# Residual sums at two block boundaries of a transformer kernel: TensorE column groups and norms by expansion

### What is the reference?

```python
def rms_norm(x, g):
    xf = x.astype(jnp.float32)
    y = xf * lax.rsqrt(jnp.mean(xf * xf, axis=-1, keepdims=True) + EPS)
    return (y * g.astype(jnp.float32)).astype(x.dtype)

# first_block, end of layer l
x_new = x + gt[:, None] * rms_norm(out, norm_post[l])
# first_block, begin of layer l + 1
h = rms_norm(x, norm_pre[l]) * (1.0 + sc[:, None]) + sh[:, None]
z = h @ w_in[l]
# second_block, begin
proj = rms_norm_2(x, g_mix[i]) @ w_in[i]
```

### Which lines change?

The mean of the squares of the new `x` is no longer taken from the new `x`. With `b` the gated branch output, `r` the factor of the first norm and `E` the mean square of the old `x`, the new one is `E + 2 r mean(x b) + r² mean(b b)`. ScalarE now writes `b` ahead of its square; VectorE makes `x b` and `b b` for each `wout` tile; TensorE adds the three rows over all eight tiles, in three groups of 32 columns of its array. GpSimd's sums at both boundaries are gone. The three rows are turned, so that tokens lie on partitions, both factors are computed on 128x4 (or 128x2) elements, and two matmuls with a broadcast column and the identity spread each factor again into a PSUM bank. VectorE then goes through the rows with four operations for each: scale `b`, add to `x`, make the high half's source, make the low half. `E` of the first input is computed at the start of the kernel. At the second boundary TensorE goes through the first four tiles in the order in which rows come (`QUAD`). In layer 1 the queries are rotated right away, ahead of the `v` tiles, attention waits for the rotation of the keys, and `dve_trig` has moved to the gate tiles. Parts of the filter work (`pe_taps`, `pe_spec`, `dve_kern`) are moved along with this.

```diff
-POOLED = (("out", 0), ("out", 1), "g_ffn")
+POOLED = ("g_ffn",)
...
+    def norm_rows(self, j, n):
+        return self.by_half(self.tmp[:, j % 2, 0:n], n), self.both_halves(4 + j % 2, 1, n), self.both_halves(2 + j % 2, 1, n)
...
+    def pe_norm_sum(self, l, j, n):
+        pe = self.pe
+        for q, src in enumerate(self.norm_rows(j, n)):
+            pe.wait_ge(*self.at(("sq", "xb", "bb")[q], ("out", l), j))
+            m = pe.matmul(self.by_half(self.M[0][32 * q:32 * q + 32, 0:n], n), self.c["mean_all"][:, 0:32], src, start=(j == 0), stop=(j == KT - 1), tile_position=(0, 32 * q))
+        m.then_inc(*self.mark("pe_sum", "summed", ("out", l), j))
+
+    def pe_norm_turn(self, l, n):
+        self.pe.wait_ge(*self.at("norm_rows", l))
+        for i in range(n // P):
+            m = self.pe.transpose(self.M[0][:, 96 * i:96 * i + 96], self.tmp[0:96, 2, i * P:(i + 1) * P], self.ident[0:96, 0:96])
+        m.then_inc(*self.mark("pe_norm", "norm_cols", l))
+
+    def pe_norm_spread(self, l, s, i):
...
+        for e in range(2):
+            r = self.norm_r[:, 4 * i + 2 * s + e:4 * i + 2 * s + e + 1]
+            m = pe.matmul(self.spread_bank(i)[:, e * P:(e + 1) * P], r.broadcast_to([P, P]), self.ident, start=True, stop=True)
...
     def pe_cross(self):
-        for k in range(KT):
-            self.pe_cross_sum(0, k)
+        self.pe_norm_turn(0, ALL)
+        self.pe_spec(1, 0, 1)
+        for r in range(2):
+            self.pe_norm_spread(0, 0, r)
         self.pe_cross_queries(queries)
         for i, side in CROSS_KEYS:
             self.pe_cross_keys(keys[i], side, (i, side) == (0, 1))
+        self.pe_spec(1, 1, 2)
...
             if o:
-                self.pe_sum(("out", l), o - 1, n)
+                self.pe_norm_sum(l, o - 1, n)
...
-        self.pe.wait_ge(*self.at("rstd", ("out", l)))
-        for k in range(KT):
-            self.pe_sum(("res", l), k, n)
+        self.pe_norm_turn(1, TOK)
+        for r in range(2):
+            self.pe_norm_spread(1, 0, r)
...
+    def dve_branch(self, l, j, n):
...
+        v.tensor_tensor(xb, out, self.by_half(self.x[:, j, 0:n], n), ALU.mult).then_inc(*self.mark("dve_norm", "xb", ("out", l), j))
+        v.tensor_tensor(bb, out, out, ALU.mult).then_inc(*self.mark("dve_norm", "bb", ("out", l), j))
...
+    def dve_norm_factors(self, l, n):
...
+        v.reciprocal(r, r).then_inc(*self.mark("dve_norm", "norm_r", l, 0))
...
+        self.own(v.tensor_tensor(t, self.norm_cols(2, n), r, ALU.mult))
+        self.own(v.scalar_tensor_tensor(t, self.norm_cols(1, n), 2.0, t, ALU.mult, ALU.add))
+        self.own(v.tensor_tensor(t, t, r, ALU.mult))
+        for c in range(w):
+            m = v.tensor_scalar(e[:, c:c + 1], t[:, c:c + 1], e[:, c:c + 1], EPS, ALU.add, ALU.max)
+        m.then_inc(*self.mark("dve_norm", "energy", l))
+        v.wait_ge(*self.at("root_new", l))
+        v.reciprocal(r2, r2).then_inc(*self.mark("dve_norm", "norm_r", l, 1))
...
+    def dve_last_rows(self):
...
+        self.dve_norm_factors(1, TOK)
+        v.wait_ge(*self.at("spread_r", 1, 0, 0))
+        for k in range(KT + 2):
+            if k < KT:
+                self.dve_scaled(1, 0, k)
+            if k == 1:
+                v.wait_ge(*self.at("spread_r", 1, 0, 1))
+            if 1 <= k <= KT:
+                self.dve_last_sum(k - 1)
+            if k < KT:
+                self.dve_new(1, 0, k)
+            if k >= 2:
+                self.dve_last_lo(k - 2)
...
     def dve_block1(self, l):
         if l:
+            self.dve_rope(1, 4, 8)
             self.dve_tiles(6, split=False)
             self.dve_tiles(2)
-            self.dve_trig(0, 0)
+            self.dve_rope(1, 0, 2)
             self.dve_tiles(1)
-            self.dve_trig(0, 1)
+            self.dve_kern(1, 1, 2)
+            self.dve_rope(1, 2, 4)
+            self.dve_tiles(3)
...
+        if l:
+            for n_tiles, i, part in ((8, 0, 0), (2, 0, 1), (8, 1, 0), (2, 1, 1)):
+                self.dve_tiles(n_tiles)
+                self.dve_trig(i, part)
```

More of the change, by code:

```diff
@@ L329, in memory @@
         self.modA = sb("modA", [P, KT, 2])
+        self.energy = sb("energy", [P, 4])
+        self.norm_r = sb("norm_r", [P, 8])
+        self.norm_t = sb("norm_t", [P, 4])
         self.subg = [sb(f"sub_gain{l}", [P, 1]) for l in range(DEPTH)]
@@ L661, in pe_taps @@
         pe.wait_ge(*self.landed(f"hy_w3{l}"))
[L662 to L666, removed]
+        for i in some:
+            part, t = divmod(i, 2)
+            if l == 0 and i == 3:
+                pe.wait_ge(*self.at("root", "x0", 1))
+            if l and i == 3:
+                pe.wait_ge(*self.at("tap_out", l, 0))
+            pe.matmul(self.tap_bank(l, i)[:, :], hid[:, t::2], self.hy_w3[:, part * BR:(part + 1) * BR], start=True, stop=True).then_inc(*self.mark("pe_filter", "taps_mm", l, i))
     def tap_bank(self, l, i):
-        return self.M[i if l else (i + 1) % 4]
+        return self.M[1 + i % 3 if l else (i + 1) % 4]
     def tap_rows(self, l):
@@ L960, in pe_block1, with pe_last_quad @@
             if l == 0 and o == 4:
[L961 to L964, removed]
+                self.pe_taps(1, range(3))
+            if l == 0 and o == 5:
+                self.pe_taps(1, range(3, 4))
         if l == 0:
             self.pe_tap_norm(1)
-            self.pe_spec(1)
+        self.pe_norm_sum(l, KT - 1, n)
+        if l == 0:
             self.pe_cross()
             return
-        self.pe.wait_ge(*self.at("rstd", ("out", l)))
-        for k in range(KT):
-            self.pe_sum(("res", l), k, n)
+        self.pe_norm_turn(1, TOK)
+        for r in range(2):
+            self.pe_norm_spread(1, 0, r)
+    def pe_last_quad(self):
+        pe, n = self.pe, 0
+        tiles = self.tiles[self.pe_next:self.pe_next + 4]
+        for i, k in QUAD:
+            T = tiles[i]
+            s, c = T.t % SPLIT, slice(k * P, (k + 1) * P)
+            if k == 0:
+                pe.wait_ge(*self.at("tile_lo", T.t))
+                self.pe_bank(T.use)
+            if k == n:
+                pe.wait_ge(*self.at("hn", "g_mix", k))
+                n += 1
+            m = self.three(self.G[T.use % 4][:, 0:TOK], self.whi[:, s, c], self.wlo[:, s, c], self.hi(k, 0), self.lo(k, 0), k == 0, k == KT - 1)
+            if k == KT - 1:
+                m.then_inc(*self.mark("tile_used", "used", T.t))
+        self.pe_next += 4
     def pe_head(self, n):
@@ L1078, in pe_block2 @@
         b = self.M[1]
[L1079 to L1084, removed]
+        self.pe_last_quad()
+        self.pe_tiles(1)
+        for n in range(2):
+            self.pe_head(n)
         self.pe_tiles(4)
@@ L1489, in act_hn, with act_norm, act_cross_h @@
             self.act.activation(self.hi(k, 0), self.tmp[:, (0, 1, 3, 4)[k % 4], 0:TOK], ACT.Copy).then_inc(*self.mark("act_half", "hn_hi", gain, k))
[L1491 to L1496, removed]
     def act_cross_root(self, stage, s):
         self.act.activation(self.tmp[:, 2, self.half(s)], self.M[0][:, self.half(s)], ACT.Sqrt, bias=self.c["eps"]).then_inc(*self.mark("act_root", "root", stage, s))
-    def act_cross_h(self, s):
-        for k in range(KT):
+    def act_norm(self, l, n):
+        act = self.act
+        act.wait_ge(*self.at("summed", ("out", l), KT - 1))
+        act.activation(self.tmp[0:96, 2, 0:n], self.M[0][0:96, 0:n], ACT.Copy).then_inc(*self.mark("act_root", "norm_rows", l))
+        act.wait_ge(*self.at("norm_cols", l))
+        act.activation(self.norm_r[:, 0:n // P], self.norm_cols(0, n), ACT.Sqrt, bias=self.c["eps"]).then_inc(*self.mark("act_root", "root_out", l))
+        act.wait_ge(*self.at("energy", l))
+        act.activation(self.norm_r[:, 4:4 + n // P], self.energy[:, 0:n // P], ACT.Sqrt, bias=self.c["zero"]).then_inc(*self.mark("act_root", "root_new", l))
+    def act_cross_h(self, s, a, b):
+        for k in range(a, b):
             self.act.wait_ge(*self.at("h_sum", 1, s, k))
@@ L1534, in act_block1 @@
             self.act_tiles(1, split=False)
+            self.act_tiles(3)
+            self.act_kern(1, 1)
             self.act_tiles(4)
[L1536 to L1539, removed]
         else:
@@ L1565, in act_block1 @@
             return
[L1566 to L1569, removed]
+        self.act_hi()
+        self.act_norm(1, TOK)
     def act_pair(self, which, z):
@@ L1784, in dve_tile @@
                 self.dve_half("g_ffn", j - 1, 1)
+        elif kind == "wout":
+            if j:
+                self.dve_branch(l, j - 1, n)
         elif kind == "ffg":
@@ L1865, in dve_hidden, with dve_taps @@
         self.dve_sine(arg, k).then_inc(*self.mark("dve_filter", "hid_arg", l, s))
-    def dve_taps(self, l):
+    def dve_taps(self, l, some=(2, 0, 1, 3)):
         v, a = self.dve, self.tap_rows(l)[0]
         v.wait_ge(*self.landed(f"hy_decay{l}"))
-        for i in (2, 0, 1, 3):
+        for i in some:
             v.wait_ge(*self.at("taps_mm", l, i))
@@ L1874, in dve_taps @@
                 self.own(m)
```

(119 more changed lines are left out.)

149 lines of the change are left out of this document (74 added, 75 removed).

### What does the profiler show before the change?

One profiled execution on the slowest core, in us unless ns is written; L12 is line 12 of the kernel. 1 busy time (PEld: TensorE's weight loads), 2 busy tenths in 40 slices (PEclk: granted clock), 3 DMA queues, 4 the chain that ended last, 5 costly groups with the idle time before them and its releaser, 6 DMA issues.

```text
span 1431.0 us, 20879 instructions
## 1 busy us (share of the span) xinstructions
PE 1374.4 (96%) x8316; PEld 1162.7 (81%) x8316; DVE 936.4 (65%) x1688; ACT 686.8 (48%) x1190; POOL 41.6 (3%) x50
## 2 busy tenths in 40 slices
PE   6999999999999999989999999988999999999998
PEld 3676677778888887669789899987889989888878
DVE  6564664876333434398876787657877777888556
ACT  5434554134322232545455454455556746666445
POOL 0000000000000000200000000010000002000001
PEclk9999999999999999999999999998999999999999
DMA  9431351254322233513234455544543345555552
GB/s 366 169 103 59 139 197 48 71 176 144 103 90 101 91 106 104 193 59 104 88 119 133 155 174 191 180 163 137 191 133 119 104 149 175 192 191 192 198 170 74
DMA packets 57937, 202.21 MB, mean 141 GB/s; under 512 B 6288, under 2 KB 9680, under 8 KB 57840
## 3 DMA queue, kind: packets, MB, share of 16 engines
q1 hardware_dynamic: 55712, 194.27, 40.1%
q0 software_dynamic: 1760, 6.12, 1.3%
q10 hardware_dynamic: 368, 0.48, 0.1%
HBM read 199.80 MB, written 1.05 MB: 140 GB/s over the span
## 4 chain that ended last, share of the span: by engine, by line
PE 83%; DVE 10%; ACT 3%; DMA 2%; issue 1%; SPq 0%; DVEq 0%; ACTq 0%
PE gemm_bank L417 16%; PE gemm_bank L418 15%; PE gemm_bank L419 15%; PE misc_bank L417 4%; PE misc_bank L418 4%; PE misc_bank L419 4%; PE misc_bank L428 3%; PE gemm_bank L428 3%; DVE wlo L1711 2%; PE gemm_bank L573 1%; PE misc_bank L429 1%; PE gemm_bank L429 1%; PE misc_bank L573 1%; PE misc_bank L857 1%; PE gemm_bank L506 1%; PE misc_bank L816 1%
## 5 line engine op out<-in xcount | busy, mean ns | idle before, releaser
L1711 DVE TENSOR_TENSOR wlo<-raw,whi 128x1024 fp32r<-128x1024 f32 x316 | 383.1, 1223 | 74.6 <-ACT whi L1194 71.2
L1194 ACT ACTIVATE whi<-raw 128x1024 fp32r<-128x1024 f32 x316 | 332.6, 1055 | 163.3 <-PE gemm_bank L419 95.9
L417 PE MATMUL gemm_bank<-halves,wlo 128*128 128x256 f32 (+1 forms) x1152 | 376.4, 327 | 16.9 <-DVE halves L2244 4.2
L418 PE MATMUL gemm_bank<-halves,whi 128*128 128x256 f32 (+1 forms) x1152 | 361.4, 314 | 0.0
L419 PE MATMUL gemm_bank<-halves,whi 128*128 128x256 f32 (+1 forms) x1152 | 361.1, 313 | 0.0
L417 PEld LDWEIGHTS gemm_bank<-halves,wlo 128*128 128x128 f32 x1152 | 223.5, 194 | 40.6 <-issue 17.3
L419 PEld LDWEIGHTS gemm_bank<-halves,whi 128*128 128x128 f32 x1152 | 223.9, 194 | 12.0
L418 PEld LDWEIGHTS gemm_bank<-halves,whi 128*128 128x128 f32 x1152 | 224.2, 195 | 11.1 <-issue 0.7
L417 PE MATMUL gemm_bank<-arena_r,wlo 128*128 128x512 f32 (+1 forms) x320 | 108.4, 339 | 0.9 <-DVE wlo L1711 0.9
L419 PE MATMUL gemm_bank<-arena_r,whi 128*128 128x512 f32 (+1 forms) x320 | 107.8, 337 | 0.0
L418 PE MATMUL gemm_bank<-arena_r,whi 128*128 128x512 f32 (+1 forms) x320 | 107.8, 337 | 0.0
(11 more groups left out here) (417 smaller groups left out, 2261.5 us busy)
## 6 DMA issues: line engine op xcount, KB each, us to landing
raw<-in_stream SPq DMA_DIRECT2D x348, 512.0 KB, 3.3
arena<-in_stream SPq DMA_DIRECT2D x16, 512.0 KB, 12.6
x<-in_x SPq DMA_DIRECT2D x1, 1024.0 KB, 6.5
x<-in_ctx SPq DMA_DIRECT2D x1, 1024.0 KB, 9.4
y<-in_hy_decay POOLq DMA_DIRECT2D x2, 512.0 KB, 4.2
arena<-in_gm_ws POOLq DMA_DIRECT2D x2, 512.0 KB, 6.5
const_b<-in_const_b POOLq DMA_DIRECT2D x1, 635.0 KB, 6.3
y<-in_hy_w POOLq DMA_DIRECT2D x2, 256.0 KB, 3.7
```

The lines of the kernel that those rows point to most:

```text
L417: mm(out, w_lo, r_hi, start=first, stop=False)
L418: mm(out, w_hi, r_lo, start=False, stop=False)
L1194: act.activation(self.whi[:, t % SPLIT, :], self.raw_tile(t), ACT.Copy).then_inc(*self.mark("tile_hi", "tile_hi", t))
L1711: dve.tensor_tensor(self.wlo[:, t % SPLIT, :], self.raw_tile(t), self.whi[:, t % SPLIT, :].bitcast(F32), ALU.subtract).then_inc(*self.mark ...
```

### What were the times without the change?

| what | value |
|---|---|
| time, median of 3 runs | 1434.44 us (1433.94 to 1434.54) |
| the profiled execution: its own time / span | 1432.28 us / 1431.0 us |
| TensorE busy (matmul) | 1374.4 us, 96% |
| VectorE / ScalarE / GpSimd busy | 936.4 us / 686.8 us / 41.6 us |
| chain that ended last | PE 83%, DVE 10%, ACT 3%, DMA 2% |
| mean granted TensorE clock | 0.987 |

### What was predicted before the run?

TensorE, busy 96% of the span, was taken as the bound, with time to be had where it waits. 6.9 + 5.0 - 5.7 - 3.2 + 2.7 - 1.0 = 4.7 us gained, about 1429.7 us; predicted 1429.5, range 1421.5 to 1437 (8 in 10).

### Did it help?

New time over old: 1.0027, so close to no change.

| what | before | after |
|---|---|---|
| time, median (lowest to highest) | 1434.44 us (1432.60 to 1436.90), 9 runs | 1439.43 us (1436.47 to 1443.21), 9 runs |
| ratio after / before | | 1.0027, 95% interval 1.0015 to 1.0039 |
| the profiled execution: its own time / span | 1432.28 / 1431.0 us | 1436.85 / 1435.5 us |

The kernel became slower by 0.27%, with an interval wholly above 1; the two medians alone lie 5.0 us (0.35%) apart. The 9 runs of before are those taken beside the changed kernel. The head of the page of after: span, busy times, and the shares of the chain that ended last.

The account below looks back on a forecast made before the run.

Parts of the forecast that it names:

- The gaps: Last `wout` matmul to next projection, 16.0 and 15.7 us: shortened to about 11 and 8.8 us, gaining 5 and 6.9.
- What lies behind the gaps: First boundary: eight context sums leave TensorE (3.4 us), but half the spectrum, spreads and slower rows take about that back.
- The sums: Under `wout`, moved from GpSimd to TensorE: 0.95 and 0.5 us a tile, six tiles each paid, 5.7 + 3.2 us.
- The overlap of the three column groups: `wout` sums overlap; otherwise 2.6 and 1.3 us a tile, 15 us more, kernel about 1444 us; chance of slower 0.13.
- The rotation: Before attention: its 3.4 us wait for the rotation should mostly go, a gain of 2.7 us.
- The input's energy: Computing the input's energy costs up to 1 us, entered as 1.0 us lost.

### Why the forecast of a gain was wrong

The main cause: TensorE, which is busy nearly all the time under `wout`, makes sums there that GpSimd had made beside it. The two `wout` stages grew by 6.1 us in layer 0 and 4.6 us in layer 1, 10.7 us together, and 10.2 us of that are gone when seven of the eight tiles' sums are left out. The two boundaries, for whose sake this was done, gain 13.0 us in the gaps but give 3.9 us back in the stages behind them. With the sums of seven of the eight tiles left out and all the rest kept, the kernel took 1428.38 us against 1434.12 us before (ratio 0.9962), while the full change took 1439.43 us against 1434.44 us (1.0027). This one term, 0.65% or about 9.3 us, decides between faster and slower.

The forecast was 1429.5 us with a range of 1421.5 to 1437; the measured median lies 2.4 us above the range, and faster had been given a chance of 0.62. It had seen the price of the sums and had put them at 8.9 us, 1.3 us below those 10.2; what failed above all is the other side. The gains were booked where they arise and not followed to the next wait: nothing was charged behind the second boundary, too little behind the first, and nothing at the angles' new place. Step by step:

- *The gaps.* They were put at about 11 us and 8.8 us from the last `wout` matmul to the next projection; measured were 10.7 us and 8.35 us. Short operations on columns, 0.17 to 0.19 us for a reciprocal in place of 1.76 us, do what was expected of them. This step held.
- *What lies behind the gaps.* This step failed. Behind the first boundary 3.4 us of old sums were said to be taken back by the spectrum, the spreads and the slower rows; these cost 2.0 us more than the old sums, and 1.8 us of waits for VectorE's rows are new there. Behind the second nothing was charged, and 1.9 us came back: TensorE's waits in that stretch went from 3.0 us to 5.0 us, 3.8 of them for ScalarE's squares, in smaller pieces. Of the 11.9 us put down for both boundaries 9.1 us remained. A chain shortened at its head is worth the lead that is still there when the next producer's pace takes over.
- *The sums.* They were put at 0.95 us a tile in layer 0 and 0.5 us in layer 1, six tiles each, 5.7 + 3.2 = 8.9 us (six times 0.5 is 3.0, so the 3.2 doesn't follow from the price). The overlap of the three column groups, which the prediction named as its strongest risk, held: three sums of 512 columns took 0.97 us, one alone on the whole array 0.86. Leaving the sums out gave back 5.65 us in layer 0, as priced, and 4.56 us in layer 1, where the price was too low by 1.4 us. There a tile took 0.76 us: 0.57 for the groups and 0.19 lost ahead of and behind them. That loss doesn't halve with the columns: four such groups of 512 columns in the kernel before, 1.00 us long, held the stream from 588.20 to 589.85 us, 1.65 us, of which two `wout` matmuls are 0.46 and 0.19 are lost. The other 0.5 us by which layer 0's stage grew are not the sums', were not priced, and were not traced to one cause.
- *The rotation.* This step failed too. Attention's wait of 3.4 us for the rotated queries and keys was to give 2.7 us. It gave 3.4 us, and 0.65 us of clock behind it, and most of that was lost again: the angles that left the stretch before attention went under the gate tiles, where VectorE then falls behind and TensorE idles (155 in place of 169 matmuls in one 20 us stretch), 2.9 us in all. The forecast did not price the new place at all. With only this part of the change made the kernel took 1432.66 us, ratio 0.9997, which is no gain beyond the interval (0.9987 to 1.0006); with only the angles put back the changed kernel was at 1.0021, inside the interval of the full change.
- *Unpriced.* The new small tensors and the PSUM bank that is no longer skipped moved other data, and the matmuls of the feed-forward's first half, which the change doesn't touch, went from 395 to 400 ns, 2.2 us in all. With the old places and all else changed they are back at 395 ns. The whole kernel's ratio was then 1.0012 in place of 1.0027, but the intervals overlap.
- *The input's energy*, 1.0 us, measured 0.9.

Taken together, in the profiled pair: the boundaries came out 2.8 us less than put, the `wout` stages 1.8 us more than put for the sums, the rotation with its angles 1.55 us less (3.4 + 0.65 - 2.9 = 1.15 in place of 2.7), 1.6 us of the feed-forward (2.2 - 0.6) were not seen, nor 1.65 us of half clock, which did not come in a second profile of the same kernel; the energy was 0.1 us cheaper. These 9.3 us turn 4.7 us of gain into 4.6 us of loss, and the spans differ by 4.5 us; the ratio over all runs makes it 0.27% of 1434.44, 3.9 us. No one term was off by more than 2.8 us, but the errors lay on one side: every gain was priced at the place where it arises, and none was followed to the next wait. The range was too narrow for a sum of six such terms.

What stays open: which memory place slows the feed-forward's first half, and why the projection down behind it takes 60.97 us before and with the change, but 62.1 us both with the old places and with the seven tiles' sums left out (its matmuls' median is 395, 391, 398 and 398 ns). Between the last two and the changed kernel the places differ in one case and not in the other, so places alone don't explain it.

### What carries over to other kernels?

Work moved onto the engine that is busy all the time was paid in full here (10.2 us for sums priced at 8.9), with what is lost ahead of and behind it, which was the same for 256 columns as for 512, while the 14.2 us taken from GpSimd had stood in no step of the chain that set the end; compare the price with what the shortened chain gains after the next stage's producer has caught up, not in the gap alone. When work is moved out of one wait, price it at its new place too: a stretch of 20 us with TensorE at 100% and VectorE at 65% had less room than it seemed. After a change that adds tensors, look at the mean time of matmuls that it doesn't touch before blaming the change itself.

### What did the runs show of the hardware?

- Three 32-column groups over the same rows of the array ran side by side, each with its own moving data: 0.97 us for three fp32 sums of 512 columns, 0.57 us for three of 256. Going from whole-array matmuls to the groups and back cost 0.19 us, about half at either end, with 256 columns as with 512. Only the part ahead of the groups is seen with a change of tiling alone; an fp32 sum on the whole array loses time behind it as well (0.31 us to the second matmul in place of 0.12).
- The same matmul at full granted clock (1.00) took 395 or 400 ns on average with data at other memory places, a weight tile 2.77 or 2.83 us: 395 ns in the three profiled kernels with the old places, 400 ns in the four with the new ones. The stage in which this happens was untouched.
- 189 waits on a semaphore that was long fulfilled took TensorE 10.1 us (22.8 to 32.9 us), about 0.05 us each (10.1 / 189); 6.5 us of that lengthened the kernel, the rest fell into time in which it stood idle anyway. An engine's waits are not free when hundreds stand in a row.
